# Scan levels held as two 64x64 blocks per head, with the next unit's sums, exponentials and query-side operands moved

### What does this kernel compute?

```python
def rwkv7_scan(r, w, k, v, kk, akk, n_ctx, reverse):
    ...
    def step(state, inp):
        r_t, w_t, k_t, v_t, kk_t, akk_t = inp
        sa = jnp.einsum('bhvk,bhk->bhv', state, kk_t)
        state = (state * w_t[:, :, None, :] - sa[..., None] * akk_t[:, :, None, :]
                 + v_t[..., None] * k_t[:, :, None, :])
        return state, jnp.einsum('bhvk,bhk->bhv', state, r_t)

    _, out = lax.scan(step, jnp.zeros((bsz, h, n, n), jnp.float32), xs, reverse=reverse)
```

### What was edited?

`T`, `TT` and `X` shrink from 128 to 64 columns per head: partitions 0 to 63 hold the upper diagonal block and 64 to 127 the lower one. In levels 1 to 5 each product becomes two 64x64 products, on rows and columns 0 to 63 and 64 to 127 of the array; VectorE and ScalarE operations of a group of four heads go from 512 to 256 elements per partition. The first level's masked copy is two copies, one for each half of the partitions. Ahead of level 6 VectorE copies `TT` into a full, zeroed matrix `TTf`, and level 6 completes that. The next unit's sums move from level 3 to level 2, its exponentials behind both of ScalarE's copies there. VectorE makes `qt` and `rb` at the start of level 4 in place of GpSimd.

```diff
-    lev = np.zeros((P, 2, LEVELS, P), np.uint32)
-    for n in range(LEVELS):
+    lev = np.zeros((P, 2, LEVELS - 1, half), np.uint32)
+    for n in range(LEVELS - 1):
         b = 1 << n
         low = ((t // (2 * b)) == (j // (2 * b))) & ((t // b) % 2 == 1) & ((j // b) % 2 == 0)
-        lev[:, 0, n], lev[:, 1, n] = low, low.T
+        for d, mask in enumerate((low, low.T)):
+            lev[:half, d, n], lev[half:, d, n] = mask[:half, :half], mask[half:, half:]
...
-        T = ph.sb("T", [P, HEADS, P])
-        TT = ph.sb("TT", [P, HEADS, P])
-        X = ph.sb("X", [P, HEADS, P])
+        T = ph.sb("T", [P, HEADS, HD])
+        TT = ph.sb("TT", [P, HEADS, HD])
+        TTf = ph.sb("TTf", [P, 2, HEADS, P])
+        X = ph.sb("X", [P, HEADS, HD])
         WU = ph.sb("WU", [P, 2, AW])
         W, U = WU[:, 0], WU[:, 1]
-        RpF = X
+        RpF = X[:].rearrange("p (a b) t -> p a (b t)", b=2)
...
+        blocks_of = (slice(0, HD), slice(HD, P))
+        in_bank = lambda h: slice(HD * (h % 4), HD * (h % 4) + HD)
+        bank_heads = lambda bank: ps[:, bank, 0:4 * HD].rearrange("p (h t) -> p h t", h=4)
...
-        BV_AT, SUMS_AT, TURN_AT = 2, 3, {4: (0, 1), 5: (2,), 6: (3,)}
+        BV_AT, SUMS_AT, QR_AT, TURN_AT = 2, 2, 4, {4: (0, 1), 5: (2,), 6: (3,)}
...
                                 if lv == LEVELS - 1:
-                                    m = nc.tensor.matmul(ps[into[d], g, cols(h)], NE[from_[d], h, 0, into[d]], T[from_[d], h, from_[d]],
+                                    m = nc.tensor.matmul(ps[into[d], g, in_bank(h)], NE[from_[d], h, 0, into[d]], T[from_[d], h],
                                                          start=True, stop=True)
-                                else:
-                                    m = nc.tensor.matmul(ps[:, x_bank(lv, g), (h % 4) * P:(h % 4) * P + P], NE[:, h, 0], T[:, h], start=True, stop=True)
+                                    continue
+                                for rows in blocks_of:
+                                    m = nc.tensor.matmul(ps[rows, x_bank(lv, g), in_bank(h)], NE[rows, h, 0, rows], T[rows, h], start=True, stop=True)
                             m.then_inc(x_mm, 1)
                         if lv == BV_AT:
                             for h in range(HEADS):
...
                             else:
                                 pe.wait_ge(tt_done, 2 * n + g + 1)
                             for h in range(4 * g, 4 * g + 4):
-                                if lv < LEVELS - 1:
-                                    m = nc.tensor.matmul(ps[:, 2 + g, (h % 4) * P:(h % 4) * P + P], TT[:, h], X[:, h], start=True, stop=True)
-                                else:
-                                    m = nc.tensor.matmul(ps[from_[d], 2 + g, cols(h)], X[into[d], h, 0:HD], TT[into[d], h, into[d]],
-                                                         start=True, stop=True)
+                                if lv == LEVELS - 1:
+                                    m = nc.tensor.matmul(ps[from_[d], 2 + g, in_bank(h)], X[into[d], h], TT[into[d], h], start=True, stop=True)
+                                    continue
+                                for rows in blocks_of:
+                                    m = nc.tensor.matmul(ps[rows, 2 + g, in_bank(h)], TT[rows, h], X[rows, h], start=True, stop=True)
                             m.then_inc(y_mm, 1)
                     if n + 1 < NU:
                         scores_ae(n + 1, 0)
                         scores_ae(n + 1, 1)
                     pe.wait_ge(y_done, 2 * LEVELS * (n + 1))
                     pe.wait_ge(qb_done, n + 1)
+                    pe.wait_ge(full_done, 2 * n + 2)
                     for h in range(HEADS):
-                        m = nc.tensor.matmul(ps[:, h // 4, (h % 4) * P:(h % 4) * P + P], TT[:, h],
+                        m = nc.tensor.matmul(ps[:, h // 4, (h % 4) * P:(h % 4) * P + P], TTf[:, d, h],
                                              qb[:, b, h].rearrange("p x d -> p (x d)"), start=True, stop=True)
                     m.then_inc(wu_mm, 1)
...
                 def sums(n):
                     if n >= 1:
                         act.wait_ge(qb_done, n)
+                        act.wait_ge(q_done, n)
+                        act.wait_ge(rb_done, n)
                     act.wait_ge(sums_mm, n + 1)
                     act.wait_ge(sub_done, n + 1)
                     nc.scalar.activation(ex[:, 0], ps[:, 6], ACT.Exp).then_inc(exp_done, 1)
...
                         lora(n + 1)
                     for lv in range(1, LEVELS):
                         for g in range(2):
-                            if g == 1 and n + 1 < NU:
-                                if lv == SUMS_AT:
-                                    sums(n + 1)
-                                if lv in TURN_AT:
-                                    turn(n + 1, TURN_AT[lv])
+                            if g == 1 and n + 1 < NU and lv in TURN_AT:
+                                turn(n + 1, TURN_AT[lv])
                             act.wait_ge(x_mm, 2 * ((LEVELS - 1) * n + lv - 1) + g + 1)
                             if lv < LEVELS - 1:
-                                nc.scalar.activation(X[:, 4 * g:4 * g + 4], ps[:, x_bank(lv, g)].rearrange("p (h t) -> p h t", h=4),
-                                                     ACT.Copy).then_inc(x_done, 1)
+                                nc.scalar.activation(X[:, 4 * g:4 * g + 4], bank_heads(x_bank(lv, g)), ACT.Copy).then_inc(x_done, 1)
                             else:
-                                nc.scalar.activation(X[into[d], 4 * g:4 * g + 4, 0:HD],
-                                                     ps[into[d], g, 4 * HD * g:4 * HD * g + 4 * HD].rearrange("p (h t) -> p h t", h=4),
-                                                     ACT.Copy).then_inc(x_done, 1)
+                                nc.scalar.activation(X[into[d], 4 * g:4 * g + 4], bank_heads(g)[into[d]], ACT.Copy).then_inc(x_done, 1)
+                        if lv == SUMS_AT and n + 1 < NU:
+                            sums(n + 1)
...
                         pool.wait_ge(tr_mm, 4 * n)
-                    tt(qt[:], kk[:, t], ex[:, 2], ALU.mult).then_inc(q_done, 1)
-                    tt(rb[:], r, ex[:, 0], ALU.mult).then_inc(rb_done, 1)
                     tt(bn[:, b], na[:], ex[:, 1], ALU.mult).then_inc(bn_done, 1)
                     tt(kb[:, b], t1[:], ex[:, 1], ALU.mult).then_inc(kb_done, 1)
...
+                nc.gpsimd.memset(TTf[:], 0.0).then_inc(full_zero, 1)
+                tt(eyes[:], ident[:, 0:HD], ident[:, HD:P], ALU.add).then_inc(eyes_done, 1)
+                pool.wait_ge(eyes_done, 1)
                 for n in range(NU):
                     if n >= 1:
                         pool.wait_ge(wu_mm, n)
-                    nc.gpsimd.tensor_copy(TT[:], ident[:].unsqueeze(1).broadcast_to([P, HEADS, P])).then_inc(init_done, 1)
+                    nc.gpsimd.tensor_copy(TT[:], eyes[:].unsqueeze(1).broadcast_to([P, HEADS, HD])).then_inc(init_done, 1)
...
-                dve.wait_ge(exp_done, 3)
-                tt(qt[:], kk[:, t], ex[:, 2], ALU.mult).then_inc(q_done, 1)
-                tt(rb[:], rkv[:, 0, t], ex[:, 0], ALU.mult).then_inc(rb_done, 1)
+
+                def queries(n):
+                    t = UNITS[n][1]
+                    dve.wait_ge(exp_done, 3 * n + 3)
+                    if n >= 1:
+                        dve.wait_ge(tr_mm, 4 * n)
+                    tt(qt[:], kk[:, t], ex[:, 2], ALU.mult).then_inc(q_done, 1)
+                    tt(rb[:], rkv[:, 0, t], ex[:, 0], ALU.mult).then_inc(rb_done, 1)
+
+                queries(0)
                 tt(kb[:, 0], t1[:], ex[:, 1], ALU.mult).then_inc(kb_done, 1)
...
                     def first_level(g):
                         dve.wait_ge(seen_done, 8 * n + 2 * g + 2)
-                        nc.vector.copy_predicated(TT[:, 4 * g:4 * g + 4], level[:, 1 - d, 0].unsqueeze(1).broadcast_to([P, 4, P]),
-                                                  NE[:, 4 * g:4 * g + 4, 0]).then_inc(tv_done, 1)
+                        for rows in blocks_of:
+                            ins = nc.vector.copy_predicated(TT[rows, 4 * g:4 * g + 4], level[rows, 1 - d, 0].unsqueeze(1).broadcast_to([HD, 4, HD]),
+                                                            NE[rows, 4 * g:4 * g + 4, 0, rows])
+                            if rows is blocks_of[0]:
+                                step(ins)
+                        ins.then_inc(tv_done, 1)
                         dve.wait_ge(tv_done, 2 * (LEVELS - 2) * n + g + 1)
                         nc.vector.transpose(flat(T, g), flat(TT, g)).then_inc(y_done, 1)
...
-                        mask = level[:, d, lv].unsqueeze(1).broadcast_to([P, 4, P])
+                        mask = level[:, d, min(lv, LEVELS - 2)].unsqueeze(1).broadcast_to([P, 4, HD])
                         if lv == SUMS_AT and n + 1 < NU:
                             exclusive(n + 1)
```

(25 more changed lines are left out.)

### Where does the old version spend its time?

The page is one execution under the profiler, slowest core; times in us unless marked ns, Lnnn a source line. Parts: engine busy times, 40 slices in busy tenths (PEclk is TensorE's granted clock), DMA queues, the critical chain, the costliest instruction groups (busy, mean ns, idle before and its releaser), DMA issues. The chain is left out here.

```text
span 3048.0 us, 35764 instructions
## 1 busy us (share of the span) xinstructions
PE 2282.5 (75%) x11872; PEld 913.4 (30%) x11872; DVE 2138.2 (70%) x4983; ACT 639.6 (21%) x1623; POOL 1085.2 (36%) x927
## 2 busy tenths in 40 slices
PE   7997999988888876666666666667978677766665
PEld 3443888854222221111111111113445222211111
DVE  2336566574677778888788888885575777788887
ACT  2144322321222121112111121112033111121111
POOL 0002432312344344544444444441000444444543
PEclk9997999999999986677666666678999789876776
DMA  5243000036799999999999999997412999999998
GB/s 205 76 167 125 1 1 1 1 122 242 293 413 419 419 412 418 420 420 419 420 420 420 415 420 420 420 420 301 138 38 106 395 419 419 419 412 420 420 420 335
DMA packets 137719, 927.25 MB, mean 304 GB/s; under 512 B 17488, under 2 KB 18640, under 8 KB 32104
## 3 DMA queue, kind: packets, MB, share of 16 engines
q0 software_dynamic: 113664, 822.20, 65.7%
q1 hardware_dynamic: 23920, 103.18, 8.7%
HBM read 924.20 MB, written 1.11 MB: 304 GB/s over the span
## 5 line engine op out<-in xcount | busy, mean ns | idle before, releaser
L1620 PE MATMUL psum<-ring,diag 64*64 64x512 f32 x6144 | 1121.7, 831 | 618.5 <-DVE diag L1763 616.3
L1488 POOL DMA_INDIRECT ring<-in_uv,experts x768 | 924.1, 1203 | 1234.6 <-PE psum L1620 1019.3
L1819 DVE CUSTOM_DVE_ANT_0 ring<-ring,hcur 128x1024 f32<-128x1024 f32 x768 | 941.0, 1225 | 327.5 <-DMA ring<-in_uv,experts 296.9
L1620 PEld LDWEIGHTS psum<-ring,diag 64*64 64x64 f32 x6144 | 216.3, 168 | 1419.6 <-DVE diag L1763 1304.2
L1518 ACT ACTIVATE gel<-dots 128x1 f32<-128x1 f32 x736 | 144.2, 202 | 1425.8 <-DVE dots L1819 1414.0
L1763 DVE TENSOR_SCALAR diag<-eyes,gel,wcur 128x64 f32<-128x64 f32 x768 | 234.4, 316 | 26.1 <-ACT gel L1579 26.1
L442 PE MATMUL psum<-zT,win_ring 128*128 128x512 f32 x368 | 161.1, 598 | 5.2 <-PEq L90 5.2
L1887 PE MATMUL psum<-wqkv_ring,zT 128*128 128x512 f32 x320 | 137.6, 592 | 2.9 <-PEq L90 2.9
L1604 PE MATMUL psum<-yT,w_q 128*128 128x512 f32 (+1 forms) x256 | 134.4, 631 | 4.1 <-issue 4.1
L1179 DVE COPY_PREDICATED T<-level,psum 128x512 f32<-128x512 uint32 x80 | 57.6, 720 | 76.6 <-PE psum L918 76.3
L442 PEld LDWEIGHTS psum<-zT,win_ring 128*128 128x128 f32 x368 | 70.2, 192 | 91.0 <-issue 91.0
(11 more groups left out here) (398 smaller groups left out, 2551.3 us busy)
## 6 DMA issues: line engine op xcount, KB each, us to landing
wmod<-in_w_mod SPq DMA_DIRECT2D x32, 1024.0 KB, 8.8
w_q<-in_w_q SPq DMA_DIRECT2D x36, 512.0 KB, 7.8
wmod<-in_w_mod POOLq DMA_DIRECT2D x16, 1024.0 KB, 5.5
ring<-in_uv,experts POOLq DMA_INDIRECT x768
wqkv_ring<-in_w_qkv SPq DMA_DIRECT2D x6, 2048.0 KB, 8.9
win_ring<-in_w_in SPq DMA_DIRECT2D x23, 512.0 KB, 3.6
w_all<-in_w_o SPq DMA_DIRECT2D x8, 512.0 KB, 7.2
scores<-in_w_out SPq DMA_DIRECT2D x6, 512.0 KB, 6.0
```

Of the source, the lines that this page charges most:

```text
L1488: nc.gpsimd.indirect_dma_start(ring[:, s % RING], None, uv, bass.IndirectOffsetOnAxis(ap=experts[:, n, j:j + 1], axis=0)).then_inc(row_in[ ...
L1620: m = nc.tensor.matmul(ps[(rows, (lower, upper)[r])[c], r], diag[rows, j % DIAGS], ring[rows, j % RING, D + 512 * c:D + 512 * c + 512], st ...
L1819: nc.vector.tensor_tensor_reduce(u, u, hcur[:], 1.0, 0.0, ALU.mult, ALU.add, dots[:, j:j + 1]).then_inc(dot_done, 1)
```

### How long did it take before?

| | |
|---|---|
| median of three runs | 3053.14 us (3047.71 to 3058.83) |
| the profiled execution's own time | 3050.1 us |
| its span in the trace | 3048.0 us |
| mean granted TensorE clock | 0.826 |
| busy share PE, DVE, ACT, POOL | 75%, 70%, 21%, 36% |
| level products of lines 902 and 918, 128x128, 640 matmul records each | 87.5 and 81.9 us |
| masked copies of line 1179, 128x512, 80 | 57.6 us |
| copies of line 1019, 128x512, 80 | 47.8 us |

### What happened to the run time?

Faster: a run takes 1.1% less time than it did.

The changed kernel takes 3020.14 us, the median of four runs (3017.88 to 3020.36); the kernel before, run beside it, 3050.43 us (3047.65 to 3058.83). The ratio is 0.9894, with a 95% interval of 0.9873 to 0.9916: 30 us faster, where 68 had been forecast.

The account below looks back on a forecast made before the run. It took TensorE to limit the scan (43.3 of 45 us busy). Five levels saving some 1.6 us each (8), plus 1.5, less 1 exposed, gave 8.5 us per unit, 68 us over eight: 2985 us, range 2962 to 3020.

Parts of the forecast that it names:

- 1.5 us a unit: Level 4: qt and rb made by VectorE, exponentials a level earlier, return about 1.5 us of TensorE's waiting per unit.
- Blocks side by side, a plain level near 2.7 us: Levels 1 to 5: a group issues both blocks in about 0.54 us; a level falls from 4.25 to 2.7 us.
- The rival, blocks one after the other: Levels 1 to 5: sixteen records take 1.08 us, TensorE stays the limit, unit ends lengthen 1.4 us; about 3066 us; slower 0.04.
- The row that the forecast argued from: Line 939's products, alternating column halves, take 0.055 us each against 0.12 for full ones; read as halves overlapping.
- Level 4 shorter by 3.1 us with qt and rb on VectorE: Level ending at 413.15 (6.76 us): 1.6 from blocks, 1.5 from qt and rb on VectorE and earlier exponentials.
- Level 2 shorter by 1.6: Level 2, as one of five levels each said to save some 1.6 us through the halved blocks.
- the added operations: Copies into the full matrix and VectorE's two products: some 2.8 us per unit, 1 us counted as exposed.

### Why was the prediction wrong?

It forecast the direction, and that the two blocks run side by side, rightly; the size missed by more than half (30 us of 68). The step that failed is the move of qt and rb, the next unit's query-side products, from GpSimd to VectorE in level 4: together with earlier exponentials it was to return 1.5 us a unit, but beside GpSimd's products it cost 3.4 (level 4 took 8.18 us against 4.81 without the collision). The main cause: qt and rb, moved to VectorE, run at the same time as GpSimd's products, each of the two engines waits for the other, TensorE waits for VectorE, and then its clock halves. With GpSimd kept from multiplying until rb was made, the kernel took 2992.4 us in place of 3020.1; with qt and rb left on GpSimd, 2992.8. Both give the lost 27 us back. The blocks alone, without any of the moves, took 3006.0: the blocks bring 46 us, the earlier sums and exponentials 13, and the collision takes 27 of these back.

The steps by one unit (us). A level is one doubling step of the inversion, and is counted from the first masked copy of the level before it to its own first masked copy:

| stretch | before | saving forecast | changed kernel | saving | with GpSimd waiting | saving |
|---|---|---|---|---|---|---|
| level 2 | 6.03 | 1.6 | 5.42 | 0.61 | 5.42 | 0.61 |
| level 3 | 4.63 | 1.6 | 2.51 | 2.12 | 2.50 | 2.13 |
| level 4 | 6.76 | 3.1 | 8.18 | -1.42 | 4.81 | 1.95 |
| level 5 | 4.25 | 1.6 | 2.93 | 1.32 | 2.89 | 1.36 |
| the rest, with levels 6 and 1 | 23.54 | 0.6 | 22.38 | 1.16 | 22.39 | 1.15 |
| unit | 45.21 | 8.5 | 41.42 | 3.79 | 38.01 | 7.20 |

- **Blocks side by side, a plain level near 2.7 us: right.** Sixteen 64x64 records issue in 0.54 us, and the plain level takes 2.51. The Trainium skill, TensorEngine Tiling (Array Packing), section Key Properties, says that different tiles can load weights and multiply in parallel; the trace agrees. The rival, blocks one after the other, would have shown 1.08 us; its price of 3066 us was also added up wrongly, as eight times the 1.4 us that it names give 3064. The row that the forecast argued from, products with 64-column weights that took half the time of full ones, did not tell overlap from smaller weights; sixteen records in the time of eight of the same size do.
- **Level 4 shorter by 3.1 us with qt and rb on VectorE: the step that failed, in its premise and in its price.** The premise was that TensorE waits there for qt and rb while GpSimd makes them. In the kernel before it did not. It waited 1.20 us, for ScalarE's copy behind the exponentials (8.4 us in seven units), and then went from one group of products to the next without a wait for either:

```profile
407.55 1.16 PE L918 MATMUL psum<-X,TT 128*128 128x128 f32 x8 [1.20 <-ACT X L1019]
...
409.44 0.95 PE L829 MATMUL psum<-ends_w,lw 128*128 128x2 f32 x8
...
410.25 0.63 PE L840 MATMUL psum<-ident,qt 128*128 128x128 f32 x4
...
410.73 0.60 PE L840 MATMUL psum<-ident,rb 128*128 128x128 f32 x4
```

So only the earlier exponentials had a wait to remove; TensorE's further products in that level, shown here with 0.95, 0.63 and 0.60 us, were no wait. As for the price, the forecast took the two for products of 0.7 us, the time of VectorE's other operations on 512 elements. They took 1.75 us each in this unit, 1.51 and 1.75 in the mean of the seven units that prepare a next one. Of the 3.37 us between 8.18 and 4.81, 2.16 lie between level 3's copy and the end of rb (5.07 against 2.91 us), which is the contention, and 1.21 between the end of rb and level 4's copy (3.11 against 1.90), where the granted clock is 0.52 against 1.00. Over seven units the changed kernel loses 24 us in this way (289.8 against 266.0 us from the first unit's first copy to the last unit's).
- **Level 2 shorter by 1.6: half a step.** TensorE has 2 us of other products there and now the sums too, so halved copies bring 0.61. The forecast gave each of five levels a plain level's saving, but of levels 2 to 5 only level 3 is plain. With the contention taken out the whole gain is 60 us (3052.16 to 2992.4): what is then left of the gap to 68 lies in levels 2 and 4 and, by little, 5, against small gains over the forecast in level 3 and in the rest.
- **What the last unit showed.** It prepares no next unit, so its levels 3 to 5 are plain: each fell from 4.24 to 2.50 us, by 1.74 where 1.6 was forecast. For the added operations 1 us a unit had been counted at the other end. With GpSimd waiting, level 5's copy to the last output takes 15.07 us where it took 15.52, so that stretch got no longer, with the copies into the full matrix in it. In the changed kernel it takes 16.47: the clock falls here too (0.58 from 611 to 615 us), though GpSimd makes no products in this unit. Why it does stays open.

The trace of the kernel before held the failed price. Its first unit already made these products on VectorE, with GpSimd beside it (timeline of the kernel before, ahead of the levels):

```profile
288.88 0.69 DVE L1116 TENSOR_TENSOR qt<-kk,ex 128x512 f32<-128x512 f32 x1 [1.87 <-ACT ex L983]
288.99 1.70 POOL L1050 TENSOR_TENSOR bn<-bn,ex 128x512 f32<-128x512 f32 x1 [5.17 <-ACT ex L983]
289.48 1.75 DVE L1117 TENSOR_TENSOR rb<-rkv,ex 128x512 f32<-128x512 f32 x1
290.66 1.72 POOL L1051 TENSOR_TENSOR qb<-kk,ex 128x512 f32<-128x512 f32 x1
291.16 1.76 DVE L1118 TENSOR_TENSOR kb<-t,ex 128x512 f32<-128x512 f32 x1
```

The first, with GpSimd still idle as it starts, takes 0.69 us; the next two 1.75. Priced at 1.75 us each, the products would have cost 2.1 us more, and the saving forecast for level 4 would have shrunk from 3.1 to 1.0, before any fall of the clock.

### What carries over to other kernels?

Before work is moved to end a wait, look in the trace whether that wait is there: the engine that uses the result must stand idle for it. Before elementwise work with two SBUF inputs goes from GpSimd to VectorE, look whether GpSimd works in that stretch: price it by a row of the same form with GpSimd busy beside it, not by VectorE's usual time. A saving in a repeated stretch is multiplied only over the repetitions that have nothing else in them. Where such a move stalls TensorE, look at the granted clock of the stretch behind the stall as well: here it cost half as much again as the stall (1.21 us beside 2.16 in one unit).

### What did the runs show of the hardware that was not expected?

- VectorE and GpSimd took turns. In the changed kernel qt is issued at 399.08 and ends at 400.83, 0.55 us after GpSimd's kb ends at 400.28; GpSimd's qb, issued at 400.24, takes 1.71 us in place of 1.27; rb, from 400.75, ends at 402.50, 0.55 us after qb ends at 401.95. With GpSimd idle the two take 0.65 and 0.68 us. The level copies and transposes of VectorE, with one input in SBUF, ran beside GpSimd's products in 0.43 and 0.45 us. The Trainium skill, SBUF — State Buffer, section Who interferes with whom, says that a VectorE instruction with two SBUF inputs contends with a GpSimd instruction that reads SBUF, and that the lock is exclusive; these times agree.
- With 64x64 products TensorE's granted clock stayed at 1.00 through the scan with qt and rb on GpSimd, and with GpSimd waiting for VectorE. In the changed kernel it fell in each of the seven units that prepare a next one, in the one looked at closely to about half behind level 4's waits (busy 1.25 of 3.60 us ahead of the fall, granted clock 0.52 after it). In that stretch a group of sixteen records took 1.12 us in place of 0.68. With the blocks alone it fell in four of seven units, each time behind a wait of 1.83 us for ScalarE's copy, and stayed at 1.00 behind the same wait in the other three: a stall went ahead of these falls, but did not bring one each time.
- Halving the elements did not halve the times: the masked copy went from 720 to 429 ns, ScalarE's copy from 597 to 383, the transpose from 711 to 445.
